# Two quarters' attention steps in one block behind every second quarter of a gate chunk

## The edit

The steps that stood behind each quarter `h` now stand behind the odd quarters only, those of two quarters together. Within a block two transposes that use bank 6 have scores or values between them. ScalarE's and VectorE's programs stay as they are.

```diff
             def round_b(r, h):
 
                 c = BG * r
-                if h == 0:
+                if h == 1:
                     scores(c + 3)
                     if r:
                         turns(c - 1, 0)
-                elif h == 1:
-                    if r:
                         values(c - 2)
-                elif h == 2:
+                elif h == 3:
                     if r:
                         turns(c - 1, 1)
                     scores(c + 4)
-                elif h == 3:
                     if r:
                         values(c - 1)
-                elif h == 4:
+                elif h == 5:
+                    turns(c, 0)
                     scores(c + 5)
-                    turns(c, 0)
-                elif h == 5:
                     turns(c, 1)
-                elif h == 6:
+                elif h == 7:
                     turns(c + 1, 0)
                     values(c)
-                else:
                     turns(c + 1, 1)
 
             def couple_a(a, h):
 
                 c = COUPLES_B - 1 + a
-                if h == 0:
+                if h == 1:
                     values(c - 1)
-                elif h < 3:
-                    turns(c, h - 1)
-                elif c + 4 < COUPLES:
-                    scores(c + 4)
+                    turns(c, 0)
+                elif h == 3:
+                    if c + 4 < COUPLES:
+                        scores(c + 4)
+                    turns(c, 1)
```

## What the kernel has to compute

```python
h = jnp.einsum('bsd,de->bse', x, w)
qa, ka, va, qb, kb, vb, ga, gb = jnp.split(h, SPLIT_POINTS, axis=-1)
...
s = jnp.einsum('nbqkgd,nbckd->nbkgqc', qb, kb, preferred_element_type=jnp.float32) * SCALE + bias
s = jnp.where(valid[None, :, None, None], s, -jnp.inf)
p, lse = softmax_weights(s, sink_b)
o = jnp.einsum('nbkgqc,nbckd->nbqkgd', p.astype(v.dtype), vb)
...
mix = (jax.nn.sigmoid(ga) * pa + jax.nn.sigmoid(gb) * pb) @ w_out
```

## The kernel as it stood

| | before |
|---|---|
| time, median of 3 | 1667.84 us (1665.42 to 1667.98) |
| profiled execution | 1669.3 us, span 1667.5 us |
| TensorE busy | 1649.8 us, 99% of the span |
| VectorE busy | 973.5 us, 58% |
| ScalarE busy | 699.1 us, 42% |
| chain that ended last | TensorE 97%, VectorE 1%, ScalarE 1%, DMA 1% |
| granted TensorE clock, mean | 0.998 of full speed |

### Its profile

How to read it: one execution, slowest core, us unless ns; L and a number is a source line. 1 busy time by engine, 2 the same in 40 slices (tenths; PEclk the granted TensorE clock), 3 DMA queues, 4 the chain that set the end, 5 groups by cost and what they waited for, 6 DMA issues and landing times.

```text
span 1667.5 us, 31726 instructions
## 1 busy us (share of the span) xinstructions
PE 1649.8 (99%) x12461; PEld 1609.6 (97%) x12461; DVE 973.5 (58%) x1338; ACT 699.1 (42%) x1053; POOL 129.2 (8%) x225
## 2 busy tenths in 40 slices
PE   8999999999999999999999999999999999999998
PEld 8999999878799999999899999999999999999998
DVE  4477767666499886666945445444444444444553
ACT  4444444456553333443534334344333333333443
POOL 1112222421201100000000000000000000000000
PEclk9999999999999999999999999999999999999999
DMA  6699999687468876678497888877788788657662
GB/s 202 202 328 307 342 338 346 204 269 245 164 231 280 283 261 222 226 241 259 144 311 253 253 262 251 265 248 261 246 294 252 248 267 257 197 164 243 193 195 102
DMA packets 205826, 410.89 MB, mean 246 GB/s; under 512 B 12412, under 2 KB 108534, under 8 KB 201488
## 3 DMA queue, kind: packets, MB, share of 16 engines
q1 hardware_dynamic: 178480, 254.08, 47.3%
q10 hardware_dynamic: 8160, 91.66, 16.5%
q0 software_dynamic: 19104, 64.00, 11.5%
HBM read 403.50 MB, written 94.92 MB: 299 GB/s over the span
## 4 chain that ended last, share of the span: by engine, by line
PE 97%; DVE 1%; ACT 1%; DMA 1%; issue 0%; ACTq 0%; DVEq 0%
PE bank L1571 95%; PE bank L1574 2%; DMA xs_s<-in_x_sample_dram 1%; ACT whi L699 0%; DVE wlo L1086 0%; DVE SP L1207 0%; DVE RS L1488 0%; DVE U L1469 0%; DVE SUMS L1424 0%; DVE X1L L1476 0%; ACT KTB L878 0%; DVE SUMS L1426 0%; ACT PT L807 0%; DVE SP L1187 0%; ACT L1027 0%
## 5 line engine op out<-in xcount | busy, mean ns | idle before, releaser
L1086 DVE TENSOR_TENSOR wlo<-raw,whi 128x1024 fp32r<-128x1024 f32 x473 | 577.0, 1224 | 584.6 <-ACT whi L699 583.7
L699 ACT ACTIVATE whi<-raw 128x1024 fp32r<-128x1024 f32 x473 | 499.8, 1060 | 776.7 <-PE bank L1571 632.3
L1571 PE MATMUL bank<-X1H,whi 128*128 128x288 f32 x1408 | 416.9, 296 | 1.8 <-DVE X1L L1476 1.6
L1571 PE MATMUL bank<-X1L,whi 128*128 128x288 f32 x1408 | 415.4, 295 | 0.0
L1571 PE MATMUL bank<-X1H,wlo 128*128 128x288 f32 x1408 | 414.0, 294 | 0.0
L1571 PE MATMUL bank<-XH,whi 128*128 128x288 f32 x1248 | 378.0, 303 | 0.0
L1571 PE MATMUL bank<-XL,whi 128*128 128x288 f32 x1248 | 368.5, 295 | 0.0
L1571 PE MATMUL bank<-XH,wlo 128*128 128x288 f32 x1248 | 367.2, 294 | 0.0
L1571 PEld LDWEIGHTS bank<-X1H,whi 128*128 128x128 f32 x1408 | 263.8, 187 | 2.5 <-issue 2.0
L1571 PEld LDWEIGHTS bank<-X1H,wlo 128*128 128x128 f32 x1408 | 265.2, 188 | 0.0
L1571 PEld LDWEIGHTS bank<-X1L,whi 128*128 128x128 f32 x1408 | 264.3, 188 | 0.0
(11 more groups left out here) (299 smaller groups left out, 1524.4 us busy)
## 6 DMA issues: line engine op xcount, KB each, us to landing
raw<-in_w_ffn_in_dram SPq DMA_DIRECT2D x176, 512.0 KB, 4.8
raw<-in_w_in_dram SPq DMA_DIRECT2D x156, 512.0 KB, 6.0
out_dram<-in_cache_b_dram ACTq DMA_DIRECT2D x28, 2336.0 KB, 11.3
raw<-in_w_ffn_out_dram SPq DMA_DIRECT2D x88, 512.0 KB, 4.8
KST<-in_cache_b_dram POOLq DMA_DIRECT2D x32, 512.0 KB, 5.7
QST<-tok_scratch POOLq DMA_DIRECT2D x32, 512.0 KB, 7.8
VST<-in_cache_b_dram POOLq DMA_DIRECT2D x16, 1024.0 KB, 7.8
raw<-in_w_out_dram SPq DMA_DIRECT2D x32, 512.0 KB, 5.0
```

The costliest lines, as they stand in the source:

```text
L699: nc.scalar.activation(whi[s][:, :], raw[s][:, :], ACT.Copy).then_inc(hi_done, 1)
L1086: nc.vector.tensor_tensor(wlo[s][:, :], raw[s][:, :], whi[s][:, :].bitcast(F32), ALU.subtract).then_inc(lo_done, 1)
L1571: return nc.tensor.matmul(out, lhsT, rhs, start=start, stop=stop, **kw)
```

## On the chip

The kernel needs nearly the same time, 0.37% more.

| | before | after |
|---|---|---|
| median | 1667.19 us (8 runs, 1665.42 to 1668.13) | 1672.71 us (8 runs, 1670.73 to 1676.19) |
| profiled span | 1667.5 us | 1672.7 us |
| TensorE waits for VectorE's normalised weights | 1.5 us in 2 waits | 10.6 us in 7 waits |

The ratio, taken over all runs and so not quite the quotient of the medians, is 1.0037, with a 95% interval of 1.0028 to 1.0047. The change makes the kernel 5.5 us slower by the medians.

A forecast was written before the change was run, and what follows sets the result against it. TensorE was taken to bound the kernel, doing 97% of the chain that ended last. Waits of 8.2 us plus 0.4 us, less 2.6 us of block edges, made it 6.0 us slower: 1674.0 us, range 1670.5 to 1677.0.

The forecast's parts named there:

- New waits in mixer A: Mixer A's couples: seven couples each wait about 1.4 us, 9.8 us instead of 1.55 us, so 8.2 us more.
- the chain from second to next first transposes: Mixer A's couples: copy, split, subtraction and normalisation take 4.2 to 4.4 us, against 2.9 us of TensorE's own work.
- The last values' wait for ScalarE's copy: End of mixer A's couples: the last values wait some 0.4 us longer.
- Fewer block edges: Both gate chunks' phases: 27 attention blocks fewer save about 2.4 us, with little more from entries, 2.6 us in all.
- No new wait in mixer B's rounds: Mixer B's rounds: ScalarE's copy of the transposes, 0.5 us long, fits behind the scores or values put between.
- The other side: Mixer A's couples: shorter split chain, waits near before, only saved block edges show, 1665 us; no separate chance given.

## Afterwards

### Why the prediction was right

**The main cause.** The change moved the second transposes of each mixer A couple behind the next quarter and its scores. ScalarE's program copies them and then splits the next weight chunk; VectorE's program subtracts the low part of that chunk and then normalises the next couple; TensorE's next couple begins with transposes of that couple. Moving the first link later moved the last one, and TensorE waited: 10.6 us in seven waits, where it had been 1.5 us in two. With VectorE's normalisation put ahead of the low part, and nothing else changed, the waits are 0 and the kernel takes 1661.57 us instead of 1672.71 us. With the second transposes put ahead of the scores in their block instead, five of the seven waits fall from 1.5 to 0.47 us and the kernel takes 1668.31 us. The first shows that the wait runs through VectorE's order, the second that it hangs on the place of the second transposes.

**What each engine does in between.** The profile shows VectorE idle for 3.10 us in front of the subtraction, while the input of the normalisation behind it was complete. The Trainium skill says why it doesn't step around ("TensorE: Matmul & The Clock Gate", section "Architectural detail: the array is 16× 32×32, not 1× 128×128"): ScalarE and VectorE work strictly first in, first out. The trace agrees, with those 3.10 us. TensorE did the same: with gate products waiting behind them in its program, it idled 1.51 us for transposes.

**Term by term.** The prediction was 1674.0 us, 6.0 us slower than its base of 1667.84 us (the median of the first three runs). Measured were 5.5 us by the medians of eight runs and 6.6 us in the stretch. The mechanism was the one forecast. The terms below add up to the 6.6 us of the stretch, 0.6 us more than forecast. Why the medians show 1.1 us less than the stretch stays open, so that the median came within 0.5 us of the forecast is partly luck.

- New waits in mixer A: predicted were seven waits of 1.4 us, 9.8 us in place of 1.55 us. Measured were seven of 1.5 us, 10.6 us in place of 1.5 us. The forecast took 4.2 to 4.4 us for the chain from second to next first transposes, and 2.9 us for TensorE's own work; they measured 4.45 and 2.94 us. Two parts were a little short: ScalarE's copy starts 0.58 us after the transposes (399.76 to 400.34) where 0.53 us had been taken, and its split 0.63 us after the copy (400.34 to 400.97) where 0.4 to 0.6 us had been taken. In ScalarE's program the issue of a cache transfer, 0.52 us long, stands between copy and split; that it is the reason was not tested.
- The last values' wait for ScalarE's copy: 0.4 us more predicted, 0.3 us more measured (from 0.3 to 0.6 us).
- Fewer block edges, that is fewer changes from gate products to attention steps and back: 2.6 us predicted. With VectorE's normalisation put ahead of the low part in both, the regrouped kernel's stretch is 2.4 us shorter than the other's.
- No new wait in mixer B's rounds: with these rounds changed alone, the waits for normalised weights stayed at 1.5 us and the kernel took 1664.16 us, faster than before. One wait there, for the maxima of the logits, fell from 0.7 to 0.3 us, which had not been forecast.

**The other side.** The strongest way out was that the chain is shorter than it was strung together, so that only the saved edges show, at 1665 us. It was not shorter. But the edges were really there to be saved: with the normalisation ahead the regrouped kernel takes 1661.57 us, and the kernel before with the same order on VectorE 1664.60 us. The change was sound on TensorE, and lost on the order of work on the engines that feed it, which it left as it was; VectorE's order alone was enough to mend it.

**Left open.** The medians of all changed kernels lie 0.8 to 1.6 us better than their stretches say, and the profiles differ ahead of the stretch, where the programs are the same. The cause of that is not known.

### What to carry to other kernels

When an instruction is moved on a saturated engine, follow what it releases through the other engines' program order until it comes back: here one copy, a split and a subtraction for a much later chunk stood between a moved transpose and the next one, and the loop of 4.45 us had only 2.94 us of TensorE's work to hide behind. Before regrouping work on the engine that bounds the kernel, put what that engine needs next ahead of what it needs later on the engines that feed it; the same regrouping took 1672.71 us without that and 1661.57 us with it, where the kernel before took 1667.43 us, and 1664.60 us with the better order alone. A busy share doesn't show such a loop: VectorE was 58% busy in both kernels.

### What the runs showed of the hardware

- Going back to gate products costs time on its own. The first of them behind a block takes 0.38 to 0.40 us where the next take 0.29 us in the timelines, and the product behind it starts 0.22 to 0.24 us later where the others stand 0.13 us apart. Over the prompt attention's gate chunks the products of `XH` and `whi`, one of which stands first behind every block, took 5.5 us more than those with `XL` before the change and 2.8 us more after it, with about half of the blocks gone.
- Which steps follow each other inside a block matters. In the change's timelines values or scores start 0.42 to 0.48 us after transposes, but gate products 0.24 to 0.31 us after them; transposes start 0.80 us after values and 0.86 us after scores, no later than gate products did there before. By these steps a block that ends with transposes is a few hundredths of a microsecond cheaper, as long as nobody waits for them. That fits the kernel with transposes ahead of scores in five blocks, where the waits fell by 5.2 us and the stretch by 4.96 us, 0.2 us short; so small a difference was not tested by itself.
- With the issue of a transfer on ScalarE's queue between them in the program, ScalarE's copy and its split start 0.63 us apart in the kernel after (400.34 to 400.97) and 0.60 us in the kernel before (416.90 to 417.50). Where none stands between them, in mixer B's rounds of the kernel before, it is 0.39 us (344.30 to 344.69). No kernel without the transfer was timed, so that the issue is the reason is not shown.
